# Pair stage of a hybrid decoder step: sample logits ahead of the LRU gates, one projection and two ScalarE functions moved

**Profile.** One profiled execution on the slowest core, in us unless ns is written; L12 is line 12 of the kernel. 1 busy time (PEld: TensorE's weight loads), 2 busy tenths in 40 slices (PEclk: granted clock), 3 DMA queues, 4 the chain that ended last, 5 costly groups with the idle time before them and its releaser, 6 DMA issues.

```text
span 2921.0 us, 55041 instructions
## 1 busy us (share of the span) xinstructions
PE 2876.8 (98%) x21664; PEld 2815.2 (96%) x21664; DVE 1462.1 (50%) x2025; ACT 986.9 (34%) x1295; POOL 118.5 (4%) x104
## 2 busy tenths in 40 slices
PE   7999999999999999999999999999999999999999
PEld 6999999898899999999999999998889999999998
DVE  4434356677545444343554343576665444444444
ACT  4212123555533332111332211335554333321124
POOL 1000001000000010000100000100000001000001
PEclk9999999999999999999999999999999999999999
DMA  3222223333222222222222222233332222222222
GB/s 119 86 75 84 87 72 99 89 93 89 79 79 86 86 87 76 83 86 74 86 83 78 87 87 86 73 89 89 95 102 67 86 79 94 77 83 87 84 75 90
DMA packets 299022, 248.82 MB, mean 85 GB/s; under 512 B 20643, under 2 KB 296307, under 8 KB 298919
## 3 DMA queue, kind: packets, MB, share of 16 engines
q1 hardware_dynamic: 296775, 242.44, 26.9%
q0 software_dynamic: 2144, 4.98, 0.5%
HBM read 240.04 MB, written 7.34 MB: 85 GB/s over the span
## 4 chain that ended last, share of the span: by engine, by line
PE 95%; DVE 2%; issue 1%; ACT 1%; DVEq 1%; DMA 0%; POOLq 0%; ACTq 0%; SPq 0%
PE ps L464 87%; PE ps L630 1%; PE ps L568 1%; PE ps L569 1%; PE ps L570 1%; PE ps L648 1%; PE ps L610 1%; DVE tmp L1059 1%; PE ps L695 0%; PE ps L617 0%; PE ps L632 0%; DMA xin<-in_x_sample 0%; PE ps L663 0%; ACT whi L795 0%; POOLq L1471 0%
## 5 line engine op out<-in xcount | busy, mean ns | idle before, releaser
L795 ACT ACTIVATE whi<-wraw 128x1024 fp32r<-128x1024 f32 x452 | 471.9, 1045 | 1554.6 <-PE ps L464 1542.7
L464 PE MATMUL ps<-hh,whi 128*128 128x288 f32 x4480 | 965.9, 297 | 11.7 <-DVE wlo L1053 5.3
L464 PE MATMUL ps<-hl,whi 128*128 128x288 f32 x4480 | 959.1, 296 | 0.0
L464 PE MATMUL ps<-hh,wlo 128*128 128x288 f32 x4480 | 959.1, 296 | 0.0
L1053 DVE TENSOR_TENSOR wlo<-wraw,whi 128x1024 fp32r<-128x1024 f32 x452 | 543.9, 1204 | 401.1 <-ACT whi L795 400.3
L464 PEld LDWEIGHTS ps<-hh,whi 128*128 128x128 f32 x4480 | 722.5, 189 | 14.5 <-DVE wlo L1053 6.3
L464 PEld LDWEIGHTS ps<-hl,whi 128*128 128x128 f32 x4480 | 722.7, 189 | 0.0
L464 PEld LDWEIGHTS ps<-hh,wlo 128*128 128x128 f32 x4480 | 722.3, 189 | 0.0
L1087 DVE TENSOR_TENSOR tmp<-tmp,ps 128x576 f32<-128x576 f32 x176 | 132.6, 753 | 505.3 <-PE ps L464 504.3
L464 PE MATMUL ps<-ah,wlo 128*128 128x288 f32 x1408 | 302.2, 296 | 0.0
L464 PE MATMUL ps<-ah,whi 128*128 128x288 f32 x1408 | 302.2, 296 | 0.0
(11 more groups left out here) (296 smaller groups left out, 2425.1 us busy)
## 6 DMA issues: line engine op xcount, KB each, us to landing
wraw<-in_ffn_w_in SPq DMA_DIRECT2D x88, 1024.0 KB
wraw<-in_ffn_w_out SPq DMA_DIRECT2D x32, 1024.0 KB
wraw<-in_w_in SPq DMA_DIRECT2D x28, 1024.0 KB
wraw<-in_w_in SPq DMA_DIRECT2D x56, 512.0 KB
wraw<-in_ffn_w_out SPq DMA_DIRECT2D x16, 768.0 KB
wraw<-in_w_branch SPq DMA_DIRECT2D x24, 512.0 KB
wraw<-in_w_out SPq DMA_DIRECT2D x9, 1024.0 KB
kv<-in_cache_k SPq DMA_DIRECT2D x128, 64.0 KB, 1.9
```

What stands on the lines that cost most here:

```text
L464: last = pe.matmul(ps[slot][:, half, 0:HF], weights, rhs[:, k, half * HF:(half + 1) * HF], start=(start and c == 0 and n == 0), stop=(stop ...
L795: act.activation(split_tile(into, j, rowwise), raw_tile(slot, j, rowwise), ACT.Copy).then_inc(hi_ready, 1)
```

**Timings so far.**

| | before |
|---|---|
| median of 3 runs | 2925.71 us (2922.63 to 2926.34) |
| profiled execution, its own time | 2922.63 us |
| its span | 2921.0 us |
| TensorE busy | 2876.8 us, 98% |
| VectorE busy | 1462.1 us, 50% |
| ScalarE busy | 986.9 us, 34% |
| TensorE on the chain that ended last | 95% |
| granted clock | 0.998 |

**Task.**

```python
def hybrid_layer(x, p, attn_fn, lru_h0, lru_buf, sc_buf):
    x = x + 0.5 * swiglu(rms_norm(x, p['ffn1_norm']), p['ffn1_w_in'], p['ffn1_w_out'])
    h = rms_norm(x, p['mix_norm'])
    q, k, v, f, bx_in, by_in, sb, sc, sx, g = split_columns(h @ p['w_in'])
    ...
    o_a = attn_fn(q, k, v, logf)
    xc, lru_buf_new = causal_dwconv(bx_in, lru_buf, p['lru_conv_w'])
    xc = xc + p['lru_conv_b']
    hb, h_last = rg_lru(xc, lru_h0, p['lru_wa'], p['lru_ba'], p['lru_wx'], p['lru_bx'], p['lru_lambda'])
    o_b = hb * jax.nn.gelu(by_in)
    uc, sc_buf_new = causal_dwconv(sc * sx, sc_buf, p['sc_conv_w'])
    o_c = sb * uc
    ...
    x = x + merged @ p['w_out']
    x = x + 0.5 * swiglu(rms_norm(x, p['ffn2_norm']), p['ffn2_w_in'], p['ffn2_w_out'])
```

**Modification.** TensorE's order in a step of the pair stage changes, and with it the numbers of the tiles. The short-conv C projection (tile 8) becomes tile 6, ahead of the transposes of the cached keys (now 7 and 8). The sample logits (15) become tile 13 and the transposes of the new keys (16) tile 14; the two gate products (13 and 14) become 15 and 16, behind them. ScalarE and VectorE follow this order. On VectorE the maximum over the sample logits moves ahead of a weight split, and the last weight split of the step ahead of the scan. On ScalarE GELU moves from near the end of the step to just ahead of the square root, and the last weight split ahead of the copies of the second head's probabilities. SyncE and GpSimd wait on the renumbered tiles. Nothing is added or removed.

```diff
--- before.py
+++ after.py
@@ -413,7 +413,7 @@
                     pages_of("cache_k")
                     load(pr, 3, L, p, ("w_in", 0, KD, p * P + COL_SB, P))
 
-                    wait_apart(sp, filled[pr.slot(7)], pr.turn(7, L, p) + 1)
+                    wait_apart(sp, filled[pr.slot(8)], pr.turn(8, L, p) + 1)
                     pages_of("cache_v")
                 mg = S["merge"]
                 with sp.Fori(0, mg.steps) as i:
@@ -610,13 +610,14 @@
                             last = pe.matmul(ps[pr.slot(k)][:, half, 0:HF], bones, tmp[k - 3][:, half * HF:half * HF + HF], start=True, stop=True)
                         last.then_inc(filled[pr.slot(k)], 1)
                     plain(pr, 5, 3, range(KD), hh, hl, L, p)
+                    plain(pr, 6, 4, range(KD), hh, hl, L, p)
+
                     pe.wait_ge(kv_loaded, it * 512 + 256)
-                    for k in (6, 7):
+                    for k in (7, 8):
                         wait_psum(pr, k, L, p)
                         for g in range(8):
-                            last = pe.transpose(ps[pr.slot(k)][:, g // 4, (g % 4) * P:(g % 4 + 1) * P], kv[:, (k - 6) * 8 + g, :], ident)
+                            last = pe.transpose(ps[pr.slot(k)][:, g // 4, (g % 4) * P:(g % 4 + 1) * P], kv[:, (k - 7) * 8 + g, :], ident)
                         last.then_inc(filled[pr.slot(k)], 1)
-                    plain(pr, 8, 4, range(KD), hh, hl, L, p)
 
                     pe.wait_ge(qk_ready, it + 1)
                     for k in (9, 10, 11):
@@ -640,20 +641,11 @@
                             last.then_inc(logits_ready, 1)
                     plain(pr, 12, 5, range(KD), hh, hl, L, p)
 
-                    pe.wait_ge(xc_ready, it + 1)
-                    pe.wait_ge(wab_loaded, it * 64 + 64)
-                    for k in (13, 14):
-                        wait_psum(pr, k, L, p)
-                        for half in range(2):
-                            last = pe.matmul(ps[pr.slot(k)][:, half, 0:XB // 2], wab[:, k - 13, :],
-                                             tmp[3][:, half * (XB // 2):(half + 1) * (XB // 2)], start=True, stop=True)
-                        last.then_inc(filled[pr.slot(k)], 1)
-
-                    wait_psum(pr, 15, L, p)
-
-                    for k in (6, 7):
+                    wait_psum(pr, 13, L, p)
+
+                    for k in (7, 8):
                         pe.wait_ge(freed[pr.slot(k)], pr.turn(k, L, p) + 1)
-                    out = ps[pr.slot(15)][:, 0, :]
+                    out = ps[pr.slot(13)][:, 0, :]
                     pe.matmul(out[:, 0:3 * P], lhss[:], rhss[:], start=True, stop=False, skip_group_check=True)
                     pe.matmul(out[:, PAST:PAST + P], identb[:], masks[:], start=False, stop=False, skip_group_check=True)
                     for q in qeo:
@@ -662,13 +654,22 @@
                         quad = slice(32 * (s // 2), 32 * (s // 2) + 32)
                         last = pe.matmul(out[quad, 0:PAST], qeo[s % 2][:, quad], kpt[:, s * PAST:(s + 1) * PAST],
                                          start=False, stop=(s == SB - 1), skip_group_check=True, tile_position=(0, quad.start))
-                    last.then_inc(filled[pr.slot(15)], 1)
-
-                    wait_psum(pr, 16, L, p)
-                    pe.transpose(ps[pr.slot(16)][:, 0, 0:P], kp[:, N - P:N], ident)
+                    last.then_inc(filled[pr.slot(13)], 1)
+
+                    wait_psum(pr, 14, L, p)
+                    pe.transpose(ps[pr.slot(14)][:, 0, 0:P], kp[:, N - P:N], ident)
                     for b in range(4):
-                        last = pe.transpose(ps[pr.slot(16)][:, 1, b * P:(b + 1) * P], kp[:, b * P:(b + 1) * P], ident)
-                    last.then_inc(filled[pr.slot(16)], 1)
+                        last = pe.transpose(ps[pr.slot(14)][:, 1, b * P:(b + 1) * P], kp[:, b * P:(b + 1) * P], ident)
+                    last.then_inc(filled[pr.slot(14)], 1)
+
+                    pe.wait_ge(xc_ready, it + 1)
+                    pe.wait_ge(wab_loaded, it * 64 + 64)
+                    for k in (15, 16):
+                        wait_psum(pr, k, L, p)
+                        for half in range(2):
+                            last = pe.matmul(ps[pr.slot(k)][:, half, 0:XB // 2], wab[:, k - 15, :],
+                                             tmp[3][:, half * (XB // 2):(half + 1) * (XB // 2)], start=True, stop=True)
+                        last.then_inc(filled[pr.slot(k)], 1)
 
                     offs = [0, P, 3 * P, 6 * P]
                     koffs = [0, 4 * P, 7 * P, 9 * P]
@@ -918,12 +919,14 @@
                     split_ahead(pr, 3, 5, L, p)
                     act.activation(two(chunk(o, p + 4)), cols(pr.slot(5)), ACT.Copy).then_inc(free(5), 1)
 
-                    for k in (6, 7):
+                    split_ahead(pr, 4, 6, L, p)
+                    act.activation(two(tmp[5][:, 0:N]), cols(pr.slot(6)), ACT.Copy).then_inc(free(6), 1)
+                    for k in (7, 8):
                         wait_tile(pr, k, L, p)
-                        act.activation(kpt[:, (k - 6) * 1024:(k - 5) * 1024], ps[pr.slot(k)][:, :, :].rearrange("p b n -> p (b n)"), ACT.Copy)\
+                        act.activation(kpt[:, (k - 7) * 1024:(k - 6) * 1024], ps[pr.slot(k)][:, :, :].rearrange("p b n -> p (b n)"), ACT.Copy)\
                             .then_inc(free(k), 1)
-                    split_ahead(pr, 4, 8, L, p)
-                    act.activation(two(tmp[5][:, 0:N]), cols(pr.slot(8)), ACT.Copy).then_inc(free(8), 1)
+
+
                     for e in range(2):
                         act.wait_ge(max_ready, it * 3 + (e + 1))
                         for qb in LOGIT_ORDER[e]:
@@ -940,19 +943,19 @@
                             elif (e, qb) == (0, 1):
                                 ins.then_inc(exp_ready, 1)
                     split_ahead(pr, 5, 12, L, p)
-                    for k in (13, 14):
+                    act.wait_ge(max_ready, it * 3 + 3)
+                    act.activation(probs[:], ps[pr.slot(13)][:, 0, 0:3 * P], ACT.Exp, bias=small[:, 8:9], accum_out=small[:, 24:25])\
+                        .then_inc(free(13), 1)
+
+                    wait_tile(pr, 14, L, p)
+                    act.activation(kout[:, 4, :], ps[pr.slot(14)][:, 0, 0:P], ACT.Copy)
+                    act.activation(kout[:, 0:4, :].rearrange("p b n -> p (b n)"), ps[pr.slot(14)][:, 1, :], ACT.Copy).then_inc(free(14), 1)
+
+                    for k in (15, 16):
                         wait_tile(pr, k, L, p)
-                        act.activation(tmp[(4, 1)[k - 13]][:, 0:XB].rearrange("p (b n) -> p b n", b=2), ps[pr.slot(k)][:, :, 0:XB // 2],
-                                       ACT.Sigmoid, bias=prow[:, R_BA + (k - 13):R_BA + 1 + (k - 13)]).then_inc(free(k), 1)
-                    act.wait_ge(max_ready, it * 3 + 3)
-                    act.activation(probs[:], ps[pr.slot(15)][:, 0, 0:3 * P], ACT.Exp, bias=small[:, 8:9], accum_out=small[:, 24:25])\
-                        .then_inc(free(15), 1)
-
-                    wait_tile(pr, 16, L, p)
-                    act.activation(kout[:, 4, :], ps[pr.slot(16)][:, 0, 0:P], ACT.Copy)
-                    act.activation(kout[:, 0:4, :].rearrange("p b n -> p (b n)"), ps[pr.slot(16)][:, 1, :], ACT.Copy).then_inc(free(16), 1)
-
-                    act.wait_ge(free(14), pr.turn(14, L, p) + 1)
+                        act.activation(tmp[(4, 1)[k - 15]][:, 0:XB].rearrange("p (b n) -> p b n", b=2), ps[pr.slot(k)][:, :, 0:XB // 2],
+                                       ACT.Sigmoid, bias=prow[:, R_BA + (k - 15):R_BA + 1 + (k - 15)]).then_inc(free(k), 1)
+                    act.wait_ge(free(16), pr.turn(16, L, p) + 1)
 
                     act.wait_ge(free(12), pr.turn(12, L, p) + 1)
                     act.activation(tmp[0][:, 0:XB], tmp[4][:, 0:XB], ACT.Exp, scale=nbias[:, 0:1])
@@ -974,19 +977,19 @@
 
                     copy_pt(0, 17)
 
+                    act.wait_ge(by_ready, it + 1)
                     wait_tile(pr, 19, L, p)
                     act.activation(probst[:], ps[pr.slot(19)][:, 0, 0:3 * P], ACT.Copy).then_inc(free(19), 1)
+                    act.activation(chunk(o, p + 4), chunk(o, p + 4), ACT.Gelu_apprx_tanh).then_inc(gelu_ready, 1)
 
                     act.wait_ge(root_in, it + 1)
                     act.activation(tmp[5][:, 0:XB], tmp[5][:, 0:XB], ACT.Sqrt, bias=eps[:, 1:2]).then_inc(root_ready, 1)
                     split_ahead(pr, 6, 20, L, p)
+                    split_ahead(pr, 7, 20, L, p)
 
                     copy_pt(1, 21)
                     act.wait_ge(sample_pv, it + 1)
                     act.activation(probs[:, 0:2 * P], ps[pr.slot(23)][:, 1, 0:2 * P], ACT.Copy).then_inc(sample_rows, 1)
-                    split_ahead(pr, 7, 20, L, p)
-                    wait_apart(act, by_ready, it + 1)
-                    act.activation(chunk(o, p + 4), chunk(o, p + 4), ACT.Gelu_apprx_tanh).then_inc(gelu_ready, 1)
 
```

(17 more changed lines are left out.)

**Estimate beforehand.** TensorE sets the pace, with ScalarE out of room ahead of its copies: 34 to 36 us of delay, less about 2 us at each of two state transposes, gives about +31 on 2925.7, so 2956 us, 8 in 10 between 2936 and 2967.

**Effect.** The kernel now needs 1.4% more time.

| | before | after |
|---|---|---|
| median | 2925.58 us | 2967.3 us |
| lowest to highest | 2922.63 to 2926.34 | 2965.56 to 2969.23 |
| span of the profiled execution | 2921.0 us | 2965.1 us |
| TensorE busy | 2876.8 us | 2895.6 us |
| ScalarE busy | 986.9 us | 986.9 us |

The changed kernel takes 41.7 us more: ratio 1.0145, 95% interval [1.0128, 1.0163]. The kernel before was timed once more for this comparison, so that its median is of four executions.

A forecast was written before the change was run, and what follows sets the result against it.

The forecast's parts named there:

- The delay of the copies: ScalarE, pair stage: copies of the second head's transposed probabilities end some 4.3 us later a step, the weighted sums with them.
- New waits for PSUM slots: Ahead of ScalarE's copies: waits behind kpt's copy and the two sigmoids, together about 1.5 us, fall inside the delay.
- The load for each change of function set: ScalarE, ahead of the copies: two table loads that lay in waits before, 2 x 1.28 us; GELU with its load, 1.97.
- GELU kept a load of its own: ScalarE, GELU's new place: if it needed no load there, the sum would be 20 to 26 us instead of about +31.
- The credit at the state transposes: TensorE behind the two pair stages: the two waits at the state transposes shrink by about 2 us each.
- The cost of the wait: TensorE ahead of the weighted sums: eight steps times 4.3 to 4.5 us of delay is 34 to 36 us.
- TensorE's wait for the sample probabilities from VectorE: TensorE in the eight pair-stage steps: waits 4.4 us in all, 0.55 us a step, a gain in reach.

**Why the prediction was right in its mechanism and too low in its size.**

**The delay of the copies, right.** The prediction said that ScalarE, with no slack ahead of its copies of the second head's transposed probabilities, would end them 4.3 us later in each of the eight steps of the pair stage and hold up TensorE's weighted sums, which read them. Measured in one step, three waits of TensorE make the delay: 0.6 us more ahead of the logits, 0.45 us more around the transposes of the sample probabilities, and 3.3 us ahead of the sums, together 4.4 us. New waits for PSUM slots were forecast to fall inside the delay, and did. The load for each change of function set was counted as before, 1.28 us each; no load was added, but the two for sigmoid and back to exponential moved out of idle time into the path, and GELU kept a load of its own. By the Trainium skill, "ScalarE activation tables: per-element evaluation and per-set limits", section "What a function is on this engine", functions of different sets are one table load of 1283 ns apart; the trace agrees, with 1283 ns in every group of loads.

**The credit at the state transposes, right.** Two microseconds less for each layer were forecast for TensorE's wait ahead of the state transposes, which close the pair stage; the waits fell from 6.5 to 1.6 us in all.

**The cost of the wait, wrong.** The step that failed is "eight times 4.3 to 4.5 us is 34 to 36 us": it priced the wait at its length alone, left the sums behind it at their old 2.3 us and so put TensorE's clock at nothing. TensorE came out of 3.3 us of idleness with a granted clock of 0.57 and took 4.00 us over the sums in that step, 31.5 instead of 18.5 us in eight. These 13.0 us were missing: 8 x 4.37 = 35.0 us for the waits, 13.0 for the clock and less 4.9 at the state transposes make 43.1 us, and the pair stages of both layers grew by 43.7 us in the trace, 496.9 to 540.6 from the first norm product to the state transposes; the low clock ran on past the sums in two steps, for the other 0.6 us. The timed difference was 41.7 us against a forecast of about 31, and the time of 2967.3 us lies 0.3 us above the upper end of the range of 2936 to 2967. That range reached 11 us above the forecast, but no term of the prediction stood for more than the bare length of the waits.

The trace of the kernel before showed this price. Behind its waits of 3.23 us ahead of the state transposes the granted clock was 0.50 over 3.35 us in the first layer and 0.51 over 3.05 us in the second. From the state transposes to the 27th matmul of the projections behind them it took 6.51 and 5.27 us. In the changed kernel, with waits of 0.95 and 0.70 us there and a clock of 1.00, it took 4.03 and 4.00. That gave back about 3.7 us more behind the pair stages.

**The main cause** is ScalarE's new order: GELU with its table load and the second weight split stand ahead of the copies for which TensorE waits. With both put back behind the copies, the kernel took 2938.4 us, 28.9 less; with GELU alone put back it took 2944.3. In the kernel before, these two moves alone cost 7.9 us, since 1.2 us of idle time took up part of them and no wait was over 1.6 us.

**The clock is shown, not argued.** With 24 matmuls of otherwise useless work in each idle stretch of the changed kernel, the sums began at the same time behind the products ahead of them (4.39 against 4.38 us), took 2.30 us in every step, at a clock of 1.00, and the kernel took 2959.0 us instead of 2967.3. By the Trainium skill, "TensorE: Matmul & The Clock Gate", section "What's actually happening", idleness puts the array back to 1.2 GHz and activity releases it to 2.4; the traces agree, with granted clocks of 0.50 to 0.62 in the sums behind the eight idle stretches of 3.3 us and 1.00 with the stretches filled.

**What the order of tiles did.** The sample logits ahead of the gates did save TensorE's wait for the sample probabilities from VectorE, but the transposes for which that mattered now wait for a PSUM slot that the first sigmoid frees: 5.2 us in all where 4.4 were. The logits wait 4.1 us for a slot that a copy of transposed keys frees. With ScalarE's moves undone this order still cost 12.6 us: 8.5 us by these two waits, counted from start to start in the trace, and 4.1 us ahead of the sums, the state transposes waiting as before. In one of its steps the split was late by 0.8 us because its raw weights had not landed; whether the later start of the cached-value loads causes that was not tried.

**What to carry to other kernels.**

An engine that is a third busy can have no slack at the one place where the busiest engine takes its output: count what stands ahead of that instruction in its program order, table loads included, against the idle time in the same stretch. Renumbering PSUM tiles changes which reader frees a slot, so a wait that a reorder removes can come back under another name. Here a wait of TensorE of up to 1.6 us cost its length alone, and one of 3.3 us another 1.3 to 2.2 us in the matmuls behind it: price those at the low clock too, and look in the trace before for a wait of the same length and for the clock behind it.

**What the runs showed of the hardware that was not expected.**

The clock fell behind waits that are short in themselves: behind all eight of 3.3 us and behind one of 2.2 us, but behind none of some 1.3 to 1.6 us in the two kernels that had those. At the state transposes it fell behind all four of 3.2 us (in the kernel before, and with both ScalarE moves put back) and behind four of six of 2.3 us (in the other three variants): between 2.2 and 2.3 us the same wait had either outcome. After the fall the sums of one step took 3.65 to 4.46 us for the same work, so two steps with the same wait need not cost the same. A table load took its 1.28 us and the function behind it started within 0.02 us (557.05 plus 1.28, GELU at 558.35).
